# An expert gather that handles each slot singly in place of pairs

**Trace summary.** One profiled execution on the slowest core, in us unless ns is written; L12 is line 12 of the kernel. 1 busy time (PEld: TensorE's weight loads), 2 busy tenths in 40 slices (PEclk: granted clock), 3 DMA queues, 4 the chain that ended last, 5 costly groups with the idle time before them and its releaser, 6 DMA issues. The chain is left out here.

```text
span 2389.9 us, 24800 instructions
## 1 busy us (share of the span) xinstructions
PE 2140.0 (90%) x8551; PEld 1392.6 (58%) x8551; DVE 1506.0 (63%) x2989; ACT 993.5 (42%) x2304; POOL 918.4 (38%) x680
## 2 busy tenths in 40 slices
PE   7999888998998777786999889899999988888999
PEld 4787676555554323332665444565666667757887
DVE  5758456698895677755678876666776764442111
ACT  3215534434333222222544578445343345445443
POOL 3532003343334433343333534333343315205887
PEclk9998899999999999999999999999999999999999
DMA  7720045999999999999999999999999953103454
GB/s 271 265 109 1 1 187 224 381 408 404 408 403 387 416 420 421 420 418 421 373 391 374 419 401 344 397 394 386 420 420 419 419 211 141 53 1 107 179 191 159
DMA packets 111080, 726.74 MB, mean 304 GB/s; under 512 B 12519, under 2 KB 13546, under 8 KB 29802
## 3 DMA queue, kind: packets, MB, share of 16 engines
q0 software_dynamic: 74800, 540.59, 55.6%
q1 hardware_dynamic: 35520, 184.43, 20.3%
q10 hardware_dynamic: 634, 0.14, 0.0%
HBM read 716.45 MB, written 8.66 MB: 303 GB/s over the span
## 5 line engine op out<-in xcount | busy, mean ns | idle before, releaser
L1386 PE MATMUL ps<-uv_ring_a,expert_diag_a 128*128 128x512 f32 x1920 | 891.5, 609 | 141.1 <-ACT expert_diag_a L1362 122.6
L1151 POOL DMA_INDIRECT uv_ring_a<-in_peer_uv_dram,expert_idx x512 | 583.9, 1140 | 945.2 <-PE ps L1386 908.8
L1303 DVE CUSTOM_DVE_ANT_0 uv_ring_a<-uv_ring_a,x_rows 128x1024 f32<-128x1024 f32 x512 | 620.7, 1220 | 169.2 <-DMA uv_ring_a<-in_peer_uv_dram,expert_idx 168.2
L1386 PEld LDWEIGHTS ps<-uv_ring_a,expert_diag_a 128*128 128x128 f32 x1920 | 359.3, 193 | 580.9 <-issue 352.6
L1347 ACT ACTIVATE expert_gelu_a<-expert_dot_a 128x2 f32<-128x2 f32 x256 | 52.2, 204 | 783.3 <-DVE expert_dot_a L1303 783.1
L1476 POOL TENSOR_TENSOR w_low_b<-w_raw,w_high_b 128x1024 fp32r<-128x1024 f32 x96 | 229.2, 2392 | 236.2 <-ACT w_high_b L1468 185.6
L1476 DVE TENSOR_TENSOR w_low_a<-w_raw,w_high_a 128x1024 fp32r<-128x1024 f32 x142 | 173.5, 1223 | 187.3 <-ACT w_high_a L1468 186.8
L1468 ACT CAST w_high_a<-w_raw 128x1024 fp32r<-128x1024 f32 x146 | 151.0, 1038 | 90.9 <-PE ps L1489 71.5
L1362 ACT ACTIVATE expert_diag_a<-ident,expert_weight_a 128x128 f32<-128x128 f32 x480 | 168.7, 395 | 0.6 <-ACT expert_weight_a L1353 0.6
L1468 ACT CAST w_high_b<-w_raw 128x1024 fp32r<-128x1024 f32 x98 | 102.8, 1053 | 108.3 <-PE ps L1489 77.4
L1353 ACT ACTIVATE expert_weight_a<-expert_gelu_a,expert_gate 128x1 f32<-128x1 f32 x512 | 122.8, 286 | 8.9
(11 more groups left out here) (469 smaller groups left out, 3478.7 us busy)
## 6 DMA issues: line engine op xcount, KB each, us to landing
w_raw<-in_w_gu_dram SPq DMA_DIRECT2D x44, 1024.0 KB, 7.1
w_raw<-in_w_in_dram SPq DMA_DIRECT2D x24, 1024.0 KB, 5.3
w_raw<-in_w_down_dram SPq DMA_DIRECT2D x22, 1024.0 KB, 6.8
w_raw<-in_w_out_dram SPq DMA_DIRECT2D x16, 1024.0 KB, 7.6
w_raw<-in_w_peer_q_dram SPq DMA_DIRECT2D x16, 1024.0 KB, 9.1
in_raw<-in_w_in_dram SPq DMA_DIRECT2D x20, 512.0 KB, 6.6
uv_ring_a<-in_peer_uv_dram,expert_idx POOLq DMA_INDIRECT x512, 12.5
swab<-in_w_ada_dram SPq DMA_DIRECT2D x13, 512.0 KB, 6.8
```

Of the source, the lines that this page charges most:

```text
L1151: pool.indirect_dma_start(out=self.ring[:, n % self.RING, :], out_offset=None, in_=K.uv, in_offset=bass.IndirectOffsetOnAxis(ap=K.idx[self ...
L1303: dve.tensor_tensor_reduce(u, u, self.h[b][:, :], 1.0, 0.0, ALU.mult, ALU.add, self.a[:, s:s + 1]).then_inc(self.s_dot, 1)
L1386: ins = nc.tensor.matmul(self.bank(half), self.diag[q % self.DIAGS][:, :], self.ring[:, n % self.RING, D + 512 * half:D + 512 * half + 512 ...
```

**Starting point.**

| | us |
|---|---|
| time, median of 3 | 2392.97 |
| lowest, highest | 2391.09, 2401.68 |
| span of the profiled execution | 2389.9 |
| TensorE busy in it | 2140.0 (90%) |
| VectorE busy | 1506.0 (63%) |
| ScalarE busy | 993.5 (42%) |
| GpSimd busy | 918.4 (38%) |

**Computes.**

```python
def expert_block(args):                        # 128 tokens at a time, four blocks
    hb, eb, gb = args                          # hidden rows, chosen experts, gates
    a = jax.nn.gelu(jnp.einsum('td,ted->te', hb, u_tab[eb]), approximate=False)
    w = (gb * a)
    return jnp.einsum('te,ted->td', w, v_tab[eb])
...
x = x + gate2[:, None, :] * peer_mixer(h2, ...)
return rms_norm(x, final_g)                    # then the second block: attention and FFN
```

**Modification.**

`G`, the number of slots that share one gelu, one step of ScalarE's stream and one place of TensorE's, goes from 2 to 1. The planned places move with it: ScalarE's group of slot n from n + 1.1 (pair) to n + 0.6 (slot), TensorE's from 2.3 and 2.4 behind the pair's first slot to 1.3 behind the slot itself, and the update of a finished block's rows from 0.5 to 0.2 of a slot behind. The conditions that place the softmax exponentials are written by slot instead of by group, with the same slots. The scratch for dynamic DMA descriptors is given as 4096.

```diff
-    G, DIAGS, HG = 2, 4, 4
+    G, DIAGS, HG = 1, 4, 4
...
             if s == 1 and b:
-                yield place + 0.5 * self.us
+                yield place + 0.2 * self.us
                 update(b - 1)
...
     def act(self, act):
         K, G = self.K, self.G
-        per = SLOTS // G
...
-            yield self.at(G * g + 1.1)
+            yield self.at(G * g + 0.6)
             act.wait_ge(self.s_dot, G * (g + 1))
...
-            if b == 0 and g in (9, 24):
-                exps(1 if g == 9 else 2)
-            if g % per == 52 and nxt < len(self.groups):
+            if b == 0 and s in (18, 48):
+                exps(1 if s == 18 else 2)
+            if s == 104 and nxt < len(self.groups):
...
     def pe(self, pe):
-            yield self.at(n - n % self.G + 2.3 + 0.1 * (n % self.G))
+            yield self.at(n + 1.3)
...
-    nc = _bacc.Bacc("TRN2", target_bir_lowering=False, num_devices=1)
+    nc = _bacc.Bacc("TRN2", target_bir_lowering=False, num_devices=1, dynamic_dma_scratch_size=4096)
```

**After the run.** The kernel needs nearly the same time, 0.43% more.

The changed kernel took 2402.61 us (median of 8 runs, 2399.0 to 2409.24) against 2394.35 us for the kernel before in the same comparison (8 runs, 2391.09 to 2401.68). The medians are 8.3 us apart (0.34%). The ratio of the executions, which isn't the quotient of the medians, is 1.0043, with a 95% interval of 1.0028 to 1.0059: slower by 0.43%, which would be 10 us. Against the forecast of 2384 us the changed kernel is 18.6 us slower, and 0.6 us outside the range. Ratios leave out slow executions, of which there is one, 2521.24 us at a granted clock of 0.836, in the second experiment.

A forecast was written before the change was run, and what follows sets the result against it. The prediction took the DMA queues to bound the gather stage. From 2393 us it subtracted 8 us for bridged queue gaps and 1 us for the last pair's chain, with added ScalarE work nearly all hidden: 2384 us, range 2362 to 2402.

The forecast's parts named there:

- the forecast of 2384 us: Whole kernel: 2393 - 8 - 1 = 2384 us; within 0.5% given 0.42, faster by over 0.5% 0.38.
- the DMA queues bound the gather: Gather stage: queues busy throughout 700 to 900 us at 408 GB/s, so they set the pace.
- freeing ring places sooner: Gather ring: each pair's first slot freed about 2.5 us sooner, half a place more in flight on average, gaining 8 us.
- the DMA share falls below 1: Gather stage, 1150 to 1200, 1250 to 1300, 1450 to 1500 us: only dry queues allow gain; stage shortfalls sum to roughly 25 us.
- gathers can't go faster where the queues are busy: Gather stage: 512 gathers of 1 MB, one about every 2.5 us, are at the limit; earlier issue only lengthens the queue.
- The last slot's chain: End of the gather stage: the last pair's chain ends perhaps 1 us sooner.
- 52 us of extra gelus: ScalarE: 256 more gelu calls at 204 ns, nearly all hidden in its idle time.
- 45 table loads: ScalarE: loads of 1283 ns rise from 31 to perhaps 45, 18 us more, nearly all hidden.
- 783.3 us of idle time: ScalarE's idle time ahead of gelu, taken to hide nearly all of the added gelus and table loads.
- Products, weights and diagonals keep their number: Gather stage: the counts of these operations stay unchanged; no time was added for them.
- The rival that the prediction named: TensorE without slack: table loads and single-diagonal waits stop it, 20 stops of 1.3 us, about 2410 us; slower by over 0.5%: 0.20.

The follow-up runs named there:

- the second experiment: ScalarE's slots moved to their own places (n + 0.6), against the kernel with single ScalarE handling at the pairs' places: 2393.40 us, ratio 1.0003 to the kernel before.

**Why the prediction was wrong.**

**The main cause.** The change moves every slot's place in the engines' merged, fixed orders, and beside the second block's attention and projection (slots 304 to 416) those orders were fitted to pairs. Handling the slots singly on ScalarE but leaving every place as the pairs had it took 2380.4 us against 2392.0 us, 0.53% faster. Moving ScalarE's slots to their own places, one line, added 13 us (2393.4 us); slots 304 to 416 rose from 325.7 to 340.1 us, and TensorE's waits for diagonals there from 16.4 to 32.3 us. TensorE's places, the update and the scratch make the rest, from a ratio of 1.0003 to 1.0043, 7 us by the medians and about 10 by the ratios. One inversion at the boundary to the fourth block of slots makes 5 to 8 us of the loss, since putting only that order back brought the changed kernel to a ratio of 1.0011 and 2397.5 us. The loss beside the second block is larger than the whole: with only slots 304 to 511 handled singly the kernel took 2408.5 us, 16.5 us more than before.

**What bounds the kernel, and the gain.** The prediction said that the DMA queues bound the gather and that freeing ring places sooner would give about 8 us. Single handling of slots 0 to 303 alone gave 9.0 us (2382.9 against 2392.0 us), which is the size, but not by the way that was predicted, so the agreement is luck. The gain was looked for where the DMA share falls below 1, at 1150 to 1300 and 1450 to 1500 us. The first of these times lie in slots 128 to 304, which took 503.7 us before and 505.4 after, and the last lies in the stretch that lost time. The gain came in the first 128 slots (374.6 us against 382.8), in part at a full share: from 600 to 700 us the share was 1.00 and 404 GB/s before, and 1.01 and 418 GB/s after, so the prediction's step that gathers can't go faster where the queues are busy did not hold there.

TensorE's places and its clock go with that gain. The four kernels with TensorE's products of these slots at single places took 374.3 to 376.0 us for the first 128 slots, with 6.8 us at the lower clock. Of the four with the pairs' places three took 382.8 to 384.3 us, with 17.1 to 20.5 us at the lower clock, and the one with single ScalarE steps at the pairs' places took 378.3 us, with 13.7 us. As an estimate, 10.3 us less at half the clock (17.1 less 6.8) is 5 us of TensorE's work, where TensorE is busy 93 of 100 us. Whether more gathers in flight (ring places freed sooner) or the clock made the gain was not separated. The last slot's chain, which was to end 1 us sooner, ended 5.2 us behind the start of its dot against 5.7, half a us sooner.

**The ScalarE work.** The prediction said that 52 us of extra gelus and some table loads would be hidden. The gelus are: with all of them at the pairs' places the kernel was faster than before. It expected 45 table loads at the gelu where there had been 31, and 36 came, five more. From 1290 to 1660 us there are 22 before and 27 after:

```profile
L1347 ACT ACT_TABLE_LOAD x22 | 28.2, 1283 | 0.4
```
```profile
L1346 ACT ACT_TABLE_LOAD x27 | 34.6, 1283 | 0.5
```

Those five, 6.4 us of ScalarE, come with ScalarE's places. With the pairs' places and all single gelus the total over all lines from 300 to 1960 us stays at 77; with ScalarE's own places it is 82. ScalarE is busy 36.4 of 40 us from 1410 to 1450 us, so they may be a part of the 13 us, but no run took them away alone. The Trainium skill, "ScalarE: Activation LUTs", section "What ACT_TABLE_LOAD costs", gives 1283 ns for the load and about 1380 ns of drain beside it. The trace agrees on the load; of a drain it shows nothing, since ScalarE's median gap ahead of a load is 18 ns and behind it 12 ns.

**The step that failed.** The sum has terms for work and none for order. The prediction counted ScalarE's added gelus and table loads against its 783.3 us of idle time and took them as hidden, and "Products, weights and diagonals keep their number" was taken to mean that TensorE's side costs nothing. The three changed places, which the diff shows, were put at nothing without a reason. Measured, ScalarE's places cost 13 us, and the one crossing at the block boundary 5 to 8 us. At the boundary to the fourth block the changed kernel has slot 384's product, which must wait for the rows' load and update, ahead of 16 transposes that used to run during the load; the four slots from there took 22.2 us instead of 14.7, and 13.5 us with the order put back. The Trainium skill, "PSUM — Partial Sum Buffer", section "Engine vs sequencer instructions", says that the matmuls start and complete in program order and that the other compute engines' queues are strictly first in, first out. The trace agrees: TensorE idles 7.9 us with the transposes behind a wait that isn't theirs. A list of what else was planned between n + 1.3 and n + 2.3 at slots 128, 256 and 384 would have shown this one.

**The other side.** The rival that the prediction named, added stops of TensorE where it has no slack, had the right kind of mechanism and was given 0.20. It was priced as 20 added stops of 1.3 us. The measured loss is 24 us in the experiment that handles only slots 304 to 511 singly (350.5 us against 326.3 for slots 304 to 416), but the stops are hardly more, they are longer: from 1290 to 1660 us TensorE waited 20 times for a diagonal before, 20.4 us in all and 3.3 at most, and 22 times in the changed kernel, 39.9 us in all and 7.6 at most. The range's upper end of 2402 us allowed for too little of it. Of the clock the prediction said nothing: TensorE stood at the lower level of 1.2 GHz for 51.2 us in slots 304 to 416 against 20.4 before. At the boundary it fell to that level inside the wait of 7.9 us and was still there for more than half of the 16 transposes, which took 2.60 us where they had taken 1.91. How much of the loss is the clock's was not separated from the waits; with shorter fillers the time at the lower level stayed at 51.2 us, and with the boundary's order put back it was 30.7 us.

**What stays open.** How ScalarE's 13 us divide among the five table loads, the fillers that now outlast their waits (idle products that TensorE makes ahead of named slots: 0.6 us over before, 16.1 us in the changed kernel; cutting them gave 1 us by the medians and 5 us by the ratios, with intervals that overlap), the lower clock and other crossings was not settled. Nor was where the kernel with single ScalarE steps at the pairs' places gains its 11.6 us: a slot's product ended 5.7 us after its dot in slots 0 to 303, and 7.0 us before. The descriptor scratch of 4096 was not run alone. Two parts of the grouping change without it sum to +7.5 us, and the whole change with it to +8.3 us, with 5 to 6 us of noise on each part.

**What to carry to other kernels.**

Where several streams are merged into one fixed order per engine, a finer grain is two changes: the operations themselves, and their places. Make the first with every place kept (here 0.53% faster), and move places one engine at a time. Before moving one, look at each rare long wait, such as a block's update, and ask what work stood ahead of it and would come to stand behind it. Fillers in front of named waits are fitted to one order and have to be fitted again.

**What was not expected of the hardware.**

A DMA share of 1.00 is not the fullest that the queues reach. From 600 to 700 us the kernel before reads 1.00 and moves 404 GB/s; the changed kernel reads 1.01 and moves 418. From 900 to 1000 us both read 1.01 and move 420 or 421. One hundredth of the share stands beside 4% of the rate. Before, and in the changed kernel:

```profile
600.00:700.00 100.00, 93.85 (x334) 56.73 (x333) 89.41 (x224) 33.65 (x98) 36.88 (x33) 0.98 1.00 404
...
900.00:1000.00 100.00, 76.46 (x196) 33.22 (x195) 69.98 (x186) 25.77 (x100) 38.80 (x38) 0.98 1.01 420
```
```profile
600.00:700.00 100.00, 96.53 (x345) 57.32 (x344) 92.98 (x233) 42.42 (x117) 40.74 (x34) 1.00 1.01 418
...
900.00:1000.00 100.00, 79.33 (x179) 29.29 (x179) 67.56 (x187) 35.03 (x117) 38.89 (x39) 1.00 1.01 421
```
